# Attention values for two heads side by side, with a transposed output

## What was changed

The 48 units are ordered so that heads 2m and 2m+1 of one query tile follow each other. The values product takes V as the stationary operand, 64 columns per head, and streams the transposed probabilities; the two heads of a pair write partitions 0 to 63 and 64 to 127 of one PSUM bank. Their reciprocal sums are spread by a further matmul into the same bank, and VectorE copies and multiplies both into a transposed output, `OT`. ScalarE no longer scales. The transpositions ahead of the output projection are gone; high and low halves of its input are made in four parts. The second buffer of probabilities lies in a slot of the ring, so one weight load moves to a later phase, and the gathers of the cache pages wait for other counts. The five sums of the root mean square run in one go after tile 11. In layer 1 the order of the projections is keys, queries, values, but for the first group.

```diff
-        L1_SLOTS = [(hq, g, kind) for hq in range(2) for g in GORD for kind in "qkv"]
+        L1_PACKED = [(hq, g, kind) for hq in range(2) for g in GORD for kind in "qkv"]
+        L1_SLOTS = [(hq, g, kind) for hq in range(2) for g in GORD for kind in ("kqv" if hq or g != GORD[0] else "qkv")]
...
-        def pe_rms(pe, units):
+        def pe_rms(pe):
             pe.wait_ge(const_in, 16 * N_CONST)
             pe.wait_ge(rms_red, 2)
-            for i, (x, f, n, _) in list(enumerate(RMS_UNITS))[units]:
-                if i == 4:
-                    pe.wait_ge(rms_ln, 1)
-                pe.matmul(ps[:, RMS_BANKS[i], 0:n], ones, x[:, 0, f:f + n], start=True, stop=True).then_inc(rms_sum, 1)
+            for i, (x, f, n, _) in enumerate(RMS_UNITS):
+                mm = pe.matmul(rms_ps(i), ones, x[:, 0, f:f + n], start=True, stop=True)
+            mm.then_inc(rms_sum, 1)
...
-        PT = at(o, SEQ); o += SEQ
+        PT = [at(o, SEQ), ring[:, 0, 0:SEQ]]; o += SEQ
...
-        MU = [(j, h) for h in range(NH) for j in (0, 3, 1, 5, 2, 4)]
+        MU = [(j, 2 * m + e) for m in range(NH // 2) for j in (0, 3, 1, 5, 2, 4) for e in range(2)]
+        NPAIR = len(MU) // 2
...
-            def values(u):
-                j, h = MU[u]
+            def values(p):
+
+                j, h = MU[2 * p]
                 _, rows, nb = Q_TILES[j]
-                pe.wait_ge(m_tc, u + 1)
-
-                if u >= 2:
-                    pe.wait_ge(m_oc, u - 1)
+                pe.wait_ge(m_tc, 2 * p + 2)
+
+                if p >= 2:
+                    pe.wait_ge(m_oc, p - 1)
                 for b in range(2 * nb):
-                    mm = pe.matmul(ps[0:rows, 6 + u % 2, 0:64], PT[:, b * P:b * P + rows], V[:, b, h * 64:h * 64 + 64],
-                                   start=(b == 0), stop=(b == 2 * nb - 1))
+                    for e in range(2):
+                        pe.matmul(ps[64 * e:64 * e + 64, 6 + p % 2, 0:rows], V[:, b, (h + e) * 64:(h + e) * 64 + 64],
+                                  PT[e][:, b * P:b * P + rows], start=(b == 0), stop=(b == 2 * nb - 1))
+                pe.wait_ge(m_iv, 2 * p + 2)
+                for e in range(2):
+                    mm = pe.matmul(ps[64 * e:64 * e + 64, 6 + p % 2, P:P + rows], M_INV[p % 2][0:rows, e:e + 1].to_broadcast([rows, 64]),
+                                   ident[0:rows, 0:rows], start=True, stop=True)
                 mm.then_inc(m_o, 1)
...
-                    values(u - 1)
+                if u >= 2 and u % 2 == 0:
+                    values(u // 2 - 1)
                 turn(u)
-            values(len(MU) - 1)
+            values(NPAIR - 1)
...
-                act.mul(O[0:rows, j, h * 64:h * 64 + 64], ps[0:rows, 6 + u % 2, 0:64], M_INV[0:rows, u % 2:u % 2 + 1]).then_inc(m_oc, 1)
...
+                p, e = divmod(u, 2)
                 dve.wait_ge(m_p, u + 1)
-                if u >= 2:
-                    dve.wait_ge(m_oc, u - 1)
-                dve.reciprocal(M_INV[0:rows, u % 2:u % 2 + 1], M_SUM[0:rows, u % 2:u % 2 + 1]).then_inc(m_iv, 1)
+                if p >= 2:
+                    dve.wait_ge(m_o, p - 1)
+                dve.reciprocal(M_INV[p % 2][0:rows, e:e + 1], M_SUM[0:rows, e:e + 1]).then_inc(m_iv, 1)
                 dve.wait_ge(m_t, u + 1)
-                if u:
-                    dve.wait_ge(m_o, u)
+                if p:
+                    dve.wait_ge(m_o, p)
                 pv = ps[:, 4:6, :].rearrange("p a (b t) -> p (a b) t", t=P)[:, 0:2 * nb, 0:rows]
-                dve.tensor_copy(PT.rearrange("p (b t) -> p b t", t=P)[:, 0:2 * nb, 0:rows], pv).then_inc(m_tc, 1)
+                dve.tensor_copy(PT[e].rearrange("p (b t) -> p b t", t=P)[:, 0:2 * nb, 0:rows], pv).then_inc(m_tc, 1)
+
+            def output(p):
+                j, h = MU[2 * p]
+                q0, rows, _ = Q_TILES[j]
+                dve.wait_ge(m_o, p + 1)
+                dst = OT[:, h // 2, q0:q0 + rows]
+                link("dve", dve, dve.tensor_copy(dst, ps[:, 6 + p % 2, 0:rows]))
+                dve.tensor_tensor(dst, dst, ps[:, 6 + p % 2, P:P + rows], ALU.mult).then_inc(m_oc, 1)
...
-        KV_FREE = [6 * -(-GP * KVD // w) for w in (SEQ, N0)]
+        KV_FREE = [[6 * -(-(h + 1) * GP * KVD // (4 * w)) for h in range(2)] for w in (SEQ, N0)]
...
-        def pe_mix(pe):
-            for t, (_, rows, _) in enumerate(Q_TILES):
-                if t >= 4:
-                    pe.wait_ge(mx_lo, t - 3)
-                for f in range(4):
-                    mm = pe.transpose(ps[:, t % 4, f * P:f * P + rows], O[0:rows, t, f * P:(f + 1) * P], ident[0:rows, 0:rows])
-                mm.then_inc(mx_ps, 1)
...
+        MIX_PARTS = [(k, (OT, GR)[k // 4][:, k % 4:k % 4 + 2, :]) for k in (0, 2, 4, 6)]
 
         def act_mix(act):
-            for t, (q0, rows, _) in enumerate(Q_TILES):
-                act.wait_ge(mx_ps, t + 1)
-                src = ps[:, t % 4, :].rearrange("p (f t) -> p f t", f=4)[:, :, 0:rows]
-                act.copy(MIXH[:, 0:4, q0:q0 + rows], src).then_inc(mx_hi, 1)
-            act.copy(MIXH[:, 0:4, N0 - 1], MOD).then_inc(mx_hi, 1)
-            act.copy(MIXH[:, 4:8, 0:N0], GR).then_inc(mx_hi, 1)
+            for k, src in MIX_PARTS:
+                act.copy(MIXH[:, k:k + 2, 0:N0], src).then_inc(mx_hi, 1)
...
+            for i, (k, src) in enumerate(MIX_PARTS):
+                dve.wait_ge(mx_hi, i + 1)
+                dve.tensor_tensor(MIXL[:, k:k + 2, 0:N0], src, f32(MIXH[:, k:k + 2, 0:N0]), ALU.subtract).then_inc(mx_lo, 1)
+            dve.wait_ge(mx_lo, len(MIX_PARTS))
...
-            pe_warm(pe, 7, 14)
-            pe.wait_ge(mx_lo, 7)
+            pe_warm(pe, 7, 8)
...
+                    if u == 0 and k % 2 == 0:
+                        pe.wait_ge(mx_lo, k // 2 + 1)
...
-            for s in range(S_OA + 2, S_OA + 4):
-                sp_w(sp, s)
+            sp_w(sp, S_OA + 2)
...
+            sp_w(sp, S_OA + 3)
```

More of the change, by code:

```diff
@@ L132, in build @@
         KS = const[:, o:o + 256]; o += 256
-        MOD = const[:, o:o + 4]; o += 4
         assert o <= CONST_W
@@ L264, in build @@
         for j in range(len(L1_SLOTS)):
-            SRC.append(io["w_l1"][j]); DONE.append((l1_ps, L1_CNT[j]))
+            SRC.append(io["w_l1"][L1_PACKED.index(L1_SLOTS[j])]); DONE.append((l1_ps, L1_CNT[j]))
         assert len(SRC) == S_OC
@@ L520, in build, with rms_ps @@
         RQ, RK = at(O_XN, 3, N0), at(O_XN + 3 * N0, 2, T)
-        RMS_BANKS = (6, 7, 2, 5, 6)
-        RMS_UNITS = [(RQ, f, n, QL) for f, n in CH_NEED] + [(RK, f, n, KVL) for f, n in CH_ALL]
+        RMS_OUT = ((6, 0), (7, 0), (2, 0), (5, 0), (6, 352))
+        RMS_UNITS = [(RQ, f, n, QL) for f, n in CH_NEED] + [(RK, 0, 512, KVL), (RK, 512, 512, KVL), (RK, SEQ, 1, KVL)]
+        def rms_ps(i):
+            (b, f), n = RMS_OUT[i], RMS_UNITS[i][2]
+            return ps[:, b, f:f + n]
         def act_rms_squares(act):
@@ L547, in act_rms @@
             for i, (x, f, n, width) in enumerate(RMS_UNITS):
-                act.wait_ge(rms_sum, i + 1)
-                act.activation(x[:, 1, f:f + n], ps[:, RMS_BANKS[i], 0:n], ACT.Ln, bias=eps_rms, scale=1.0 / width).then_inc(rms_ln, 1)
+                act.wait_ge(rms_sum, 1)
+                act.activation(x[:, 1, f:f + n], rms_ps(i), ACT.Ln, bias=eps_rms, scale=1.0 / width).then_inc(rms_ln, 1)
             act.wait_ge(rms_ln, 5)
@@ L971, in build @@
         O_O = O_CQ
-        O = at(O_O, len(Q_TILES), 512)
+        OT = at(O_O, 4, N0)
         o = O_O + len(Q_TILES) * 512
@@ L983, in build @@
         NEWROW, KVROW = at(o, KVD), at(o + KVD, KVD); o += 2 * KVD
-        M_NEG, M_MAX, M_SUM, M_INV = (at(o + 2 * q, 2) for q in range(4)); o += 8
+        M_NEG, M_MAX, M_SUM = (at(o + 2 * q, 2) for q in range(3)); o += 6
+        M_INV = [at(o + 2 * q, 2) for q in range(2)]; o += 4
         PTAB = at(o, 1).bitcast(I32); PIECE = at(o + 1, NG); PIDX = at(o + 5, NG).bitcast(I32)
@@ L1108, in act_mla @@
                                accum_out=M_SUM[0:rows, u % 2:u % 2 + 1]).then_inc(m_p, 1)
-                if u >= 2:
-                    output(u - 2)
-            output(len(MU) - 2)
-            output(len(MU) - 1)
         def dve_mla(dve):
@@ L1165, in dve_mla @@
             ins.then_inc(dq_cp, 1)
+            wait_lo(dve, S_OA + 1)
             dve.wait_ge(mask_in, 16 * len(Q_TILES))
@@ L1171, in dve_mla @@
                 finish(u)
-            dve.wait_ge(m_tc, len(MU))
+                if u >= 2 and u % 2 == 0:
+                    output(u // 2 - 1)
+            output(NPAIR - 1)
+            dve.wait_ge(m_oc, NPAIR)
         o = O_O + len(Q_TILES) * 512
@@ L1201, in pool_pages @@
             for n in range(NG):
-                if n < 2:
-                    pool.wait_ge(m_o, KV_FREE[n])
                 if n == 2:
@@ L1206, in pool_pages @@
                 for h in range(2):
+                    if n < 2:
+                        pool.wait_ge(m_o, KV_FREE[n][h])
                     pool.indirect_dma_start(
@@ L1380, in dve_pages @@
```

(28 more changed lines are left out.)

## The computation

```python
def even_mixer(x, pos, mla_past, s0, ...):
    c_q, kv_a, g_q, g_k, g_v, g_lr, g_r = split_cols(x @ w_in, SPLIT_A)
    q = rms_norm(c_q, q_norm) @ w_uq          # 8 heads, 64 + 32
    c_kv = rms_norm(kv_a[..., :256], kv_norm)
    k_pe = rope(kv_a[:, :, None, 256:], pos)[:, :, 0]
    ...                                       # softmax(q k^T) over the keys, causal
    mla_out = jnp.einsum('blhc,chv->blhv', lat, w_uv)
    o, s_fin = gla_chunked(gq, gk, gv, log_a, s0, chunk)
    o = rms_norm(o, g_norm) * jax.nn.silu(g_r)
    out = jnp.concatenate([mla_out, o], axis=-1) @ w_out
    return out, rows, s_fin

def odd_mixer(x, bufs, w_in, w_out):
    qkv = (x @ w_in)                          # 3 groups of dilated attention
    ...
```

## The kernel as it stood

| what | value |
|---|---|
| profiled execution, its span | 1632.26 us, 1630.5 us |
| spans of the 8 cores | 1619.8 to 1630.5 us |
| TensorE busy | 1552.2 us (95%) |
| VectorE, ScalarE, GpSimd busy | 541.7, 443.9, 299.0 us |
| attention loop and its start (387 to 551 us): TensorE, VectorE, ScalarE busy | 156.10, 95.11, 57.54 us |
| mask, and copy of transposed probabilities, 128x1024 (VectorE) | 1225 ns each |
| exponential, 128x1024 (ScalarE) | 1150 ns |
| layer 1 projections, 960 to 1130 us: TensorE busy | 168.84 us |

### One profiled run, no edit

How to read it: one execution, slowest core, us unless ns; L and a number is a source line. 1 busy time by engine, 2 the same in 40 slices (tenths; PEclk the granted TensorE clock), 3 DMA queues, 4 the chain that set the end, 5 groups by cost and what they waited for, 6 DMA issues and landing times.

```text
span 1630.5 us, 23715 instructions; the slowest of 8 cores (1619.8 to 1630.5 us)
## 1 busy us (share of the span) xinstructions
PE 1552.2 (95%) x10265; PEld 1402.4 (86%) x10265; DVE 541.7 (33%) x1050; ACT 443.9 (27%) x731; POOL 299.0 (18%) x231
## 2 busy tenths in 40 slices
PE   7998999999999889999999999999998999999998
PEld 7998966756666769889999999999987999878997
DVE  4012165633565544751111001111256111452002
ACT  2123044642333232342221112222133221242002
POOL 3322110000000101422332332322332222000000
PEclk9999998998999899999999999999999999997999
DMA  6112030030001510112212122111213332442852
GB/s 216 52 55 82 1 111 0 1 82 5 1 1 59 175 73 27 52 52 78 69 45 69 64 78 78 60 62 54 72 52 133 117 117 104 132 173 96 286 195 84
DMA packets 23511, 133.01 MB, mean 82 GB/s; under 512 B 3104, under 2 KB 4649, under 8 KB 12048
## 3 DMA queue, kind: packets, MB, share of 16 engines
q1 hardware_dynamic: 22256, 122.06, 22.1%
q0 software_dynamic: 1152, 9.44, 1.7%
HBM read 128.70 MB, written 2.79 MB: 81 GB/s over the span
## 4 chain that ended last, share of the span: by engine, by line
PE 82%; DVE 9%; ACT 4%; issue 2%; DMA 2%; POOL 2%; SPq 0%; DVEq 0%; ACTq 0%
PE ps L365 16%; PE ps L367 16%; PE ps L366 16%; PE ps L2157 9%; PE ps L1011 3%; PE ps L1034 3%; PE ps L373 2%; PE ps L1022 2%; PE ps L714 2%; POOL w_lo_t L322 2%; PE ps L1959 1%; PE ps L1940 1%; DVE area L1528 1%; ACT w_hi_t L313 1%; PE ps L1053 1%
## 5 line engine op out<-in xcount | busy, mean ns | idle before, releaser
L322 POOL TENSOR_TENSOR w_lo_t<-ring,w_hi_t 128x512 fp32r<-128x512 f32 (+1 forms) x216 | 286.3, 1354 | 746.0 <-ACT w_hi_t L313 746.0
L365 PE MATMUL ps<-xh,w_hi_t 128*128 128x354 f32 (+6 forms) x1048 | 336.1, 321 | 2.8 <-POOL w_lo_t L322 2.5
L366 PE MATMUL ps<-xl,w_hi_t 128*128 128x354 f32 (+6 forms) x1048 | 334.7, 319 | 0.0
L367 PE MATMUL ps<-xh,w_lo_t 128*128 128x354 f32 (+6 forms) x1048 | 334.6, 319 | 0.0
L365 PEld LDWEIGHTS ps<-xh,w_hi_t 128*128 128x128 f32 x1048 | 197.6, 189 | 3.9 <-POOL w_lo_t L322 3.1
L366 PEld LDWEIGHTS ps<-xl,w_hi_t 128*128 128x128 f32 x1048 | 197.5, 188 | 0.3
L367 PEld LDWEIGHTS ps<-xh,w_lo_t 128*128 128x128 f32 x1048 | 197.7, 189 | 0.0
L313 ACT CAST w_hi_t<-ring 128x2048 fp32r<-128x2048 f32 (+1 forms) x63 | 111.5, 1770 | 229.2 <-PE ps L367 168.6
L365 PE MATMUL ps<-hh,w_hi_t 128*128 128x354 f32 (+1 forms) x480 | 157.2, 328 | 5.0 <-issue 2.3
L366 PE MATMUL ps<-hl,w_hi_t 128*128 128x354 f32 (+1 forms) x480 | 155.6, 324 | 0.0
L367 PE MATMUL ps<-hh,w_lo_t 128*128 128x354 f32 (+1 forms) x480 | 155.6, 324 | 0.0
(11 more groups left out here) (321 smaller groups left out, 2045.5 us busy)
## 6 DMA issues: line engine op xcount, KB each, us to landing
ring<-in_w_fi SPq DMA_DIRECT2D x36, 1024.0 KB, 5.0
ring<-in_w_l SPq DMA_DIRECT2D x18, 1024.0 KB, 5.1
ring<-in_w_fo SPq DMA_DIRECT2D x24, 704.0 KB, 4.1
area<-in_w_fi SPq DMA_DIRECT2D x8, 1024.0 KB, 14.2
ring<-in_w_a SPq DMA_DIRECT2D x6, 1024.0 KB, 6.7
area<-in_w_fo SPq DMA_DIRECT2D x8, 704.0 KB, 5.1
ring<-in_w_oa SPq DMA_DIRECT2D x4, 1024.0 KB, 8.6
area<-in_xn SPq DMA_DIRECT2D x1, 2820.0 KB, 12.4
```

The lines of the kernel that those rows point to most:

```text
L322: ins = pool.tensor_tensor(w_lo_t[:, half(s), c], raw[:, s % 2, c], f32(w_hi_t[:, half(s), c]), ALU.subtract)
L365: pe.matmul(out, lh[k], rh[k], start=(k == 0), stop=False)
L366: pe.matmul(out, lh[k], rl[k], start=False, stop=False)
L367: mm = pe.matmul(out, ll[k], rh[k], start=False, stop=(k == n - 1))
```

## A guess before measuring

TensorE was taken to bound the attention loop (85% of its chain). Loop minus 18, handover minus 4, root mean square minus 5, layer 1 about nothing: 1632 - 27 = 1605 us; predicted 1606, range 1592 to 1622.

## Timing with the edit

New time over old: 0.9764, so faster.

The changed kernel is faster: 1596.05 us in the median of 5 runs, and the ratio to the kernel before is 0.9764, 95% interval 0.9748 to 0.978, which is about 38 us of 1635. Single executions also came out up to 1790 us long, with a lower clock on a die, among them three of the four with one head after the other; they are left out of every comparison here. Stages are read from the profiled executions, 1632.26 us before and 1595.98 us after, on the core that was slowest before, core 3, which took 1592.5 us instead of 1630.5.

The account below looks back on a forecast made before the run.

Parts of the forecast that it names:

- 12 us taken back: Attention loop: less work ahead of every second transposition and VectorE's two new PSUM reads per pair cut the gain to 18 us.
- Values product: Attention loop: two column groups at about 0.06 us per instruction; 65 us become about 35 with the reciprocal's added products.
- Handover to the output projection: Ahead of the output projection: 4.4 us of transpositions go, 10.8 us shrink to about 7 of copy and subtractions: minus 4.
- Root mean square: Before the value projection: fifth sum comes one tile earlier, against waits of 5.4 us on ScalarE and 6.0 on TensorE: minus 5.
- Order of keys, queries and values in layer 1: Layer 1: the new order meets a TensorE said to be busy for 168.8 of 170 us: about nothing.
- Late data of the cache pages: Cache pages: the second page's late half costs 3 us more, counted only in the slower case of about 1641 us.
- The strongest way to the other side: Attention loop: column groups don't overlap, values stay near 65 us, added products, VectorE waits and late page: about 1641 us.

## Review

### Why the prediction was right in direction and too small

The forecast was 1606 us, a gain of 26 us on 1632; measured were 1596 us, a gain of 36 us between the profiled executions, 38.0 us on core 3, where the stages are read. The step that failed most is the 12 us taken back for waits in the attention loop, which cost 2 us. **The main cause of the measured outcome is that the values products of two heads now run at the same time in the two halves of TensorE's columns.** With the heads computed one after the other, and everything else left as changed, the kernel took 1616.8 us in place of 1596.0, and the attention loop 163.4 in place of 144.9 us. Even so the two halves still ran together for a part of the time, so their overlap is worth at least these 18.5 us. The rest is smaller: some 10 us from the root mean square, 6 at the output projection, 3 to 4 in layer 1, less 5.5 given back ahead of the cache pages.

- Values product, forecast 0.06 us per instruction from the page product with its four column groups: right. The line went from 65.6 to 32.7 us (0.060 us each). The products that spread the reciprocal were 9.1 us, not 5, so the net is 23.8 us, not 30. Part of this gap was in the forecast itself: 544 instructions of 0.06 us and 5 us are 38 us, where it had about 35.
- Waits in the loop, 12 us taken back because every second transposition has less work ahead of it: this step failed. TensorE's idle time rose by 2 us only, from 7.9 to 10.1 us, though VectorE's two new reads took 13.2 us, as forecast. The term for waits had been guessed whole, where the room could be read: VectorE's 95 plus 13 us lay far under the 140 us or so that remained. The unchanged scores gave another 3.7 us at a higher granted clock (0.99 instead of 0.96), which the forecast did not have; why it rose is not shown. Line by line that is 25 us; as lines overlap at their borders, the loop got 22.9 us shorter, in place of 18.
- Handover to the output projection, minus 4, with a copy and subtractions left over: 5.5 us to the first product (11.1 to 5.6 us) and 5.8 by the stages. The transpositions of 4.4 us went, as forecast. What was left was not the copy: the first part was ready at about 580.8 us, and 8 filler matmuls held TensorE until 583.3 us. Size a little low.
- Root mean square, minus 5 for a fifth sum that comes earlier: mechanism right, size half. The late fifth sum held up ScalarE (5.4 us), then VectorE and the load of the key table, and TensorE stood still for 6.0 us; but behind the pause it also ran at the 1.2 GHz level for 5.3 us (its matmuls 0.21 instead of 0.12 us apart), another 2.4 us. With the old root mean square put back alone, the kernel took 1607.3 us, 11 more than with the new one (9.4 on core 3), and wait and low clock were both back. The term left out the clock that follows a pause.
- Order of keys, queries and values in layer 1, about nothing: this step failed too. A TensorE busy for 168.8 of 170 us seemed to leave no room, but that stretch, 960 to 1130 us, is the gated FFN (its last eviction is at 1127.5 us) and was named wrongly ahead of the prediction. The projections of layer 1 are first taken out of PSUM at 1252 us; from 1240 to 1406 us TensorE was busy for 159.5 of 166 us, and 6.0 of the 6.5 idle us were waits for split weights. With the old order put back alone, core 3 took 4.0 us longer, 2.8 of them waits for split weights (9.5 in place of 6.7 us). The stretch that was read was not the stretch that changed.
- Late data of the cache pages, 3 us and only in the slower case: 5.5 us were lost in the faster case as well, and not to late data. The late gathers fall on 72 small matmuls, which took 6.9 us instead of 2.1 before; with the gathers held back behind them they took 1.0 us and the kernel 1592.3 us.
- The strongest way to the other side, no overlap of the column groups (1641 us): it did not happen. With one head after the other the kernel took 1616.8 us, and there the halves still ran together for some 14 us; with no overlap at all it would be about 1631 us by that estimate, under the 1641, which had 10 us of waits on VectorE in it, where TensorE's idle time rose by 2 us.

### What to carry to other kernels

Where a product has 64 columns on one side, make that side the stationary operand, put two such products into the two halves of the partitions of PSUM and alternate between them instruction by instruction; run one after the other, most of the gain was gone here (18.5 of 22.9 us), and the new shape without the overlap is worth nothing on its line (65.0 against 65.6 us), while the spread reciprocals cost 9.1 us. Read the price of the form that you are going to have from a line of the same kernel that already has it, and read each stretch by the line numbers of what changes in it. Price a pause of TensorE with the clock that follows it (here 6.0 us of pause and 2.4 us of clock), and look at which transfers a shorter stage sets off together.

### What the runs showed of the hardware

- Two heads' values products in the two halves of the columns took 32.7 us together, 32.6 and 32.4 us each by itself. Without alternation TensorE still started instructions of the second head ahead of the last ones of the first (387.26 against 387.36 us).
- The granted clock fell with a pause of 6.0 us in both kernels that have it (0.65 and 0.74 in the 8 us around its end) and stayed at 1.00, the level of 2.4 GHz, in the four profiled kernels that do not. In the attention loop before it was 0.90 from 410 to 430 and 0.93 from 430 to 450 us, at 19.2 to 19.4 of 20 us busy, and 1.00 from 450 to 510 us at 19.2 of 20; what made it fall there is not shown.
- VectorE was slower beside GpSimd. The copy of 32x1025 behind the key table took 1.66 us while GpSimd split weights and the product behind it 2.17 us, against 0.69 and 1.22 us ahead of that:

```profile
152.23 1.66 DVE L741 COPY area<-area 32x1025 f32<-32x1025 f32 x1
153.92 2.17 DVE L742 TENSOR_TENSOR area<-area 32x1025 f32<-32x1025 f32 x1
...
148.60 6.40 POOL L322 TENSOR_TENSOR w_lo_t<-ring,w_hi_t 128x512 fp32r<-128x512 f32 x4 [13.70 <-ACT w_hi_t L313]
```

```profile
147.37 0.69 DVE L745 COPY area<-area 32x1025 f32<-32x1025 f32 x1
148.09 1.22 DVE L746 TENSOR_TENSOR area<-area 32x1025 f32<-32x1025 f32 x1
...
149.98 5.47 POOL L322 TENSOR_TENSOR w_lo_t<-ring,w_hi_t 128x512 fp32r<-128x512 f32 x4 [13.96 <-ACT w_hi_t L313]
```

The first three lines are before, the other three after; GpSimd's four pieces also took 6.40 us where they collided (as with the old root mean square put back alone) and 5.47 where they hardly did. The Trainium skill, SBUF — State Buffer (Terms), says that GpSimd and VectorE share a pair of ports that one of them holds for a whole instruction. The trace agrees in that both get longer, the copy by 0.97 us.
- Beside five gathers in the same microseconds 72 small matmuls took 6.5 to 6.9 us on cores 0 to 3 and 0.6 to 1.0 us on cores 4 to 7.
